# bf16 weight scratch in DRAM with padded rows: cast DMAs in packets of one row

## The edit

Each scratch tensor gets rows of 2080 bf16 elements of which 2048 are used, so neighbouring rows no longer adjoin in DRAM. `wug_d` is a block of 128 rows of 4 KB, each followed by 64 unused bytes; `wd_d` is a block of 128 x 2 such half rows. The casts write and the loads read through views that skip the padding; the order of the work, the bytes moved and the waits stay.

```diff
-    wug_d = nc.dram_tensor("wug_d", [32, 128, 2048], BF16).ap()
-    wd_d = nc.dram_tensor("wd_d", [8, 128, 4096], BF16).ap()
+    wug_d = nc.dram_tensor("wug_d", [32, 128, 2080], BF16).ap()[:, :, 0:2048]
+    wd_d = nc.dram_tensor("wd_d", [8, 128, 2, 2080], BF16).ap()[:, :, :, 0:2048]
@@ def cast_down(r):
-                e.dma_start(out=wd_d[r], in_=w_down[r].rearrange("p c n -> p (c n)")).then_inc(d_castd[r % 2], 16)
+                e.dma_start(out=wd_d[r], in_=w_down[r].rearrange("p (a c) n -> p a (c n)", a=2)).then_inc(d_castd[r % 2], 16)
@@ def load_down(r):
-                e.dma_start(out=dst.rearrange("p c n -> p (c n)"), in_=wd_d[r]).then_inc(d_wd[r], 16)
+                e.dma_start(out=dst.rearrange("p (a c) n -> p a (c n)", a=2), in_=wd_d[r]).then_inc(d_wd[r], 16)
```

## The computation

```python
def layer(x, ...):
    h = rms_norm(x, pre_mix_w)
    p = h @ w_in                      # [q | k | v | g | B | C | hc]
    o = swish(g) * head_rms_norm(retention_chunkwise(rot(q), rot(k), v))
    yc = B * causal_dwconv(C * hc)
    x = x + rms_norm(concat([o, yc]) @ w_out, post_mix_w)
    h2 = rms_norm(x, pre_ffn_w)
    u = causal_dwconv(h2 @ w_up)
    f = (gelu(u) * (h2 @ w_gate)) @ w_down
    return x + rms_norm(f, post_ffn_w)
```

## Where the time went without the edit

| | before |
|---|---|
| median of 3 runs | 2057.81 us (2054.91 to 2209.58) |
| profiled execution | 2055.43 us, span 2053.9 us |
| spans of the 8 cores | 2041.9 to 2053.9 us |
| PE busy | 1945.3 us (95%) |
| DVE, ACT, POOL busy | 1088.3, 826.5, 542.1 us |
| mean granted TensorE clock | 0.982 |
| GpSimd's DMA queue (casts and slab loads) | 3712 packets, 32.51 MB, 10.8% of 16 engines |
| SyncE's DMA queue | 138304 packets, 284.64 MB, 45.3% |
| issue of a cast to its landing, median | 512 KB: 6.2 us; 1 MB: 15.7 us |
| store of a projection row (`f_d<-po`), issue to landing, median | 4.0 us |
| PEclk in windows of about 51 us from 103 us | 1.00, 0.91, 0.99, 0.93, 1.00, 0.93, 0.93, 1.00 |
| one cast issue on POOL | 0.58 us (up/gate), 0.50 us (down) |

### Profiler output for the unedited kernel

One profiled execution on the slowest core, in us unless ns is written; L12 is line 12 of the kernel. 1 busy time (PEld: TensorE's weight loads), 2 busy tenths in 40 slices (PEclk: granted clock), 3 DMA queues, 4 the chain that ended last, 5 costly groups with the idle time before them and its releaser, 6 DMA issues.

```text
span 2053.9 us, 34320 instructions; the slowest of 8 cores (2041.9 to 2053.9 us)
## 1 busy us (share of the span) xinstructions
PE 1945.3 (95%) x10334; PEld 911.7 (44%) x10334; DVE 1088.3 (53%) x1923; ACT 826.5 (40%) x1669; POOL 542.1 (26%) x1003
## 2 busy tenths in 40 slices
PE   4798989889888999999999999999999999999998
PEld 2343444344344444444444454444444444444443
DVE  6744546438453575277166437627726734743542
ACT  3444435335343463155045225415514523532431
POOL 5543635436444121022022102102201201210100
PEclk9999999999998999999999999999999999999999
DMA  9865455556767795277166327718716734842421
GB/s 182 170 133 99 92 124 86 136 133 130 180 114 149 263 320 154 106 231 222 52 201 203 121 105 224 208 52 251 231 70 191 238 108 153 243 148 93 154 83 63
DMA packets 142198, 319.34 MB, mean 155 GB/s; under 512 B 72680, under 2 KB 74544, under 8 KB 140224
## 3 DMA queue, kind: packets, MB, share of 16 engines
q1 hardware_dynamic: 138304, 284.64, 45.3%
q0 software_dynamic: 3712, 32.51, 10.8%
HBM read 281.64 MB, written 77.34 MB: 175 GB/s over the span
## 4 chain that ended last, share of the span: by engine, by line
PE 83%; DMA 7%; POOL 3%; DVE 3%; issue 2%; ACT 2%; DVEq 0%; POOLq 0%; ACTq 0%; SPq 0%
PE GA L600 14%; PE RR L600 14%; PE GB L600 13%; PE GB L615 11%; PE GA L615 5%; PE RR L615 5%; DMA f_d<-po 5%; PE GA L549 4%; PE GB L549 3%; PE GA L554 3%; PE GB L554 3%; DMA slab<-w_in 1%; PE GA L566 1%; PE GB L566 1%; PE RR L549 1%
## 5 line engine op out<-in xcount | busy, mean ns | idle before, releaser
L955 DVE SCALAR_TENSOR_TENSOR yc<-tmp,cvec,yc 128x512 f32<-128x512 f32 x256 | 192.3, 751 | 258.5 <-ACT yc L1188 258.3
L600 PE MATMUL GA<-hT,slab 128*128 128x512 bf16 x1408 | 321.2, 380 | 0.0
L600 PE MATMUL RR<-hT,slab 128*128 128x512 bf16 x1408 | 320.0, 379 | 0.0
L600 PE MATMUL GB<-hT,slab 128*128 128x512 bf16 x1280 | 290.9, 379 | 0.0
L1342 POOL COPY tmp<-halo_f 128x2 f32<-128x2 f32 x256 | 123.4, 482 | 464.3 <-DVE yc L959 464.3
L600 PEld LDWEIGHTS GA<-hT,slab 128*128 128x128 bf16 x1408 | 136.4, 98 | 161.9 <-issue 1.6
L600 PEld LDWEIGHTS RR<-hT,slab 128*128 128x128 bf16 x1408 | 136.0, 98 | 161.0
L959 DVE SCALAR_TENSOR_TENSOR yc<-tmp,cvec,yc 128x512 f32<-128x512 f32 x256 | 190.1, 743 | 0.8
L600 PEld LDWEIGHTS GB<-hT,slab 128*128 128x128 bf16 x1280 | 123.7, 98 | 146.3
L910 DVE TENSOR_SCALAR st_y<-st_y 128x1 f32<-128x1 f32 (+1 forms) x33 | 5.1, 154 | 341.6 <-ACT junk L1171 341.6
L1157 ACT ACTIVATE qrot<-yc 128x512 bf16<-128x512 f32 x256 | 161.1, 629 | 16.3 <-DVE yc L959 16.2
(11 more groups left out here) (359 smaller groups left out, 3101.4 us busy)
## 6 DMA issues: line engine op xcount, KB each, us to landing
slab<-wug_d SPq DMA_DIRECT2D x256, 512.0 KB, 4.1
f_d<-po SPq DMA_DIRECT2D x32, 512.0 KB, 4.0
wug_d<-w_ug POOLq DMA_DIRECT2D x32, 512.0 KB, 6.2
xr<-xp SPq DMA_DIRECT2D x32, 512.0 KB, 6.9
x_d<-xr SPq DMA_DIRECT2D x32, 512.0 KB, 6.7
xr<-x_d SPq DMA_DIRECT2D x32, 512.0 KB, 3.9
yp<-xr SPq DMA_DIRECT2D x32, 512.0 KB, 2.6
xa<-xp SPq DMA_DIRECT2D x30, 512.0 KB, 5.5
```

The source lines that it names most:

```text
L600: x = e.matmul(pair[:, u * 512:(u + 1) * 512], lhsT=wugv[:, q % NWUG, u, k, :], rhs=hT[:, t % 2, :, k, :], start=(k == 0), stop=(k == 7))
L955: e.scalar_tensor_tensor(out=a, in0=up[:, 1:513], scalar=fwc(c, 1), in1=a, op0=ALU.mult, op1=ALU.add).then_inc(s_a1, 1)
```

## Measured

Run time stayed within half a per cent, down by 0.39%.

The changed kernel took 2046.35 us (median of 6 runs) against 2055.1 us of the kernel before, measured beside it: a ratio of 0.9961 with a 95% interval of 0.9949 to 0.9972. That is faster by 0.4%, where 2.1% was forecast. One run of each kernel fell in a state in which the cores of one die are slower (2226.37 and 2209.58 us), and the ratio leaves it out.

A forecast was written before the change was run, and what follows sets the result against it. TensorE was taken as the limit through the first 720 us except at the seams, where stores queue behind casts. Idle of 42.1 us plus about 15 us slow running made 57; less 13 left, 44 us gained: 2014 us, range 1998 to 2042.

The forecast's parts named there:

- some 57 us: At the six seams: TensorE idle 42.1 us in six waits, plus about 15 us of slow running after them.
- 44 us: At the six seams: the gain forecast from one-row packets, 57 us less 13 us left standing.
- at most 13 us of all losses: At the seams: 13 us of the 57 us left standing; the last seam was to keep some idle.
- The seam as the place: Between two sequence tiles: the only place in the first 720 us where TensorE is not the limit.
- the chain from store to eviction to TensorE: At the seam: third eviction waits for the first store to land, next tile's matmuls for that eviction; 42.1 us idle.
- the stretch in which store and casts move side by side: At the seam: one-row packets of store and cast alternate finely, so the store lands in 10 us or less.
- the price of a cast row: On a DMA engine: at most 0.8 us, from a 512 KB cast landing in 6.2 us, 8 rows per engine.
- the store lands in 10 us or less: At the seam: from cast rows of at most 0.8 us beside store rows of at most 0.5 us.
- The prediction's rival: At the seams: store and cast share bandwidth rather than turns, little changes, 2050 us; outcome "same" given 0.46.

## Afterwards

### Why the prediction was wrong

The prediction said that the kernel loses some 57 us at the six seams between tiles, because the store of a projection row waits behind 32 KB cast packets; that with packets of one row store and cast would alternate, the store would land in 10 us or less, and 44 us would come back (2014 us). The time came to 2046.35 us, a ratio of 0.9961 (0.9949 to 0.9972).

**Main cause.** The change cut the packets but left 1.5 MB of casts in the queue at the moment of the store, and nearly all of it still goes before the store has landed: at the first seam of the slowest core 364 of 384 cast rows had gone by then. With the packets cut, the stores that the chain of waits runs through took 12.6 to 15.7 us at the first five seams on the slowest core (14.5 to 16.7 us before, on the slowest one then), and 20.7 against 25.8 us at the last (its second store now, its first before). TensorE's waits for the row that can't be evicted until a store has landed fell only from 38.6 to 28.7 us on that core, where at most 13 us of all losses were to be left. With the casts issued at other steps, away from the seam, and nothing else changed, the store lands in 2.8 us in the median with 32 KB packets, those waits are zero, and the kernel takes 0.980 of the time before; with packets of a row and the casts moved likewise, it takes 0.978. With packets of a row and 1 MB, 512 KB or none left at the seam the ratios are 0.982, 0.976 and 0.978, against 0.996 with 1.5 MB.

**What was right.** The seam as the place, the chain from store to eviction to TensorE, and most of its size: the two runs with all casts moved away recover 41 and 50 us (from 2054.68 us to 2014.03 and 2004.51) of the 57 us. Also the stretch in which store and casts move side by side: it was to take 8 turns of a cast row and a store row, 10 us or less (by its own bounds of 0.8 and 0.5 us, 10.4 us), and it took 6.9 to 9.3 us at the six seams of the slowest core. And the price of a cast row was within its bound of 0.8 us: in the packets' records 0.32 us at best, about 0.5 us in the mean at the first seam of the slowest core.

**The step that failed** is "the store lands in 10 us or less", for which store and casts were to alternate from the store's arrival; the wait for the store's first row was put at nothing, without a reason. In the trace of the slowest core the store issued at 182.94 us moved nothing for 6.9 us, while 9 cast rows passed on each of the 16 engines (in the mean); only then did both queues move, and 8.8 us later the store had landed, 15.7 us after its issue. At the six seams this first wait took 3.6 to 6.9 us, and without it each of these stores would have kept to 10 us; TensorE's waits that remain are of its size (2.1 to 9.0 us a seam). On core 4 it took 2.8 to 4.2 us, the first stores landed in 7.9 to 10.5 us, nearly as forecast, and 9.9 us of the waits were left.

The prediction's rival, that store and casts share bandwidth rather than turns so that little changes (2050 us), came nearer to the measured time. The 6.9 us in which casts moved and the store did not are not a sharing; in the 8.8 us behind them a share of bandwidth isn't excluded.

The page "DMA: Bandwidth & Descriptors" of the Trainium skill (section "Queues, rings and completion order") says that a DMA engine takes its queues in turn and drains a packet of about 9 to 17 descriptors from one before it switches. If a row is one descriptor, the 9 to 11 rows ahead of the store at the first seam on cores 3 and 4 would agree with that, but the 2 to 3 rows ahead of it at the last two seams would not; and since the profile names no engine, the turns of a single engine are not shown.

**A second loss: the slowest core sets the time.** The mean core gained 13.5 us and the slowest 9.4 us. In every pair of neighbours one core came out ahead, by 12 to 16 us where it was 4 to 9 us before; the cores ahead gained 17.1 us in the mean, the cores behind 10.0 us, so even the cores ahead are far from 44 us. At the first seam cast rows pass at 24 a microsecond on core 3 (120 from 184 to 189 us) and at 40 on core 4 (160 from 181 to 185 us). That neighbours take bandwidth from each other is an inference from these numbers: no run took one of them away. The page "HBM Reference" of the Trainium skill (section "Specifications (TRN2)") states that the two cores of a pair share the bandwidth of one HBM domain; no run here shows it by itself.

**A third: the next transfer in line.** When the same 32 KB casts were queued behind the first two stores instead of ahead, the waits on the eviction vanished at the seams, but the next tile's loads of `x` now stood behind the casts; ScalarE waited 36.6 us for them, TensorE 21.2 us for a tile that ScalarE evicts late (`kT`), and the kernel took 2042.76 us (0.994). The two stores landed in 3.0 us at the first seam, but before the casts moved a packet, so this shows the order and not how the two share the engines. A small part of it shows in the changed kernel too: 2.7 us of waits on `kT` on core 3, 6.7 us on core 4, at most 0.9 us on any core before.

What stays open: what sets how much passes ahead. It is no fixed number of rows: at the last two seams, where the store was issued 0.4 us behind the 512 KB cast and 0.1 us ahead of the 1 MB one (at the first seam 1.7 and 1.1 us behind them), 2 to 3 rows an engine passed on core 3 instead of 9. So the lead of the casts bears on it, but no run varied that alone. With packets of half a row about as many bytes passed, in more packets; that run had a new wait of GpSimd's (29.6 us before the issue of casts), so it settles nothing finer.

### What to carry to other kernels

Before splitting packets to let an urgent transfer through, count the bytes that are queued when it is issued: here 1.5 MB in small packets cost nearly what 1.5 MB in large ones did, while with the same casts issued a dozen steps earlier no wait at the seam was left. Then follow the queue past the first waiter: the third and fourth transfer in line, a load that an in-order engine needs, can turn a rescued store into the same wait elsewhere. And when the metric is the slowest core, read the seam on the core that is behind, not only on the mean.

### What the hardware showed beyond that

- A store issued behind casts waited 6.9 us for its first row on core 3 (182.94 to 189.8 us), although both queues move at about the same rate once it has begun (48 rows to 43 in two microseconds); queued ahead of the casts, two stores landed in 3.0 us.
- With the same bytes cast in half rows GpSimd stood 29.6 us, at most 20.7 us at a time, before issuing the 1 MB down cast, where the changed kernel shows no such wait; the reason isn't shown.
- Small pauses cost twice: behind a wait of 5.9 us TensorE took 3.57 us for a group of 8 matmuls at a granted clock of 0.50 (1.2 GHz), and 1.82 us for the same group 7 us later at 1.00; the mean granted clock rose from 0.985 on core 3 of the changed kernel to 0.995 on that core when the casts were moved away.
